# Stick-breaking attention: both heads' key blocks in one step, their products side by side

### What does this kernel compute?

```python
def stick_breaking_attention(q, k, v):
    """A[t,s] = beta[t,s] * prod_{s<j<t} (1 - beta[t,j]), s < t."""
    scale = dh ** -0.5
    ...
    z = jnp.einsum('bqhd,bkhd->bhqk', qb, kb).astype(jnp.float32) * scale
    mask = s_idx[None, :] < t_idx[:, None]
    log_beta = jax.nn.log_sigmoid(z)
    log_keep = jnp.where(mask, jax.nn.log_sigmoid(-z), 0.0)
    after = lax.cumsum(log_keep, axis=3, reverse=True) - log_keep
    att = jnp.where(mask, jnp.exp(log_beta + after), 0.0)
    outs.append(jnp.einsum('bhqk,bkhd->bqhd', att.astype(v.dtype), vb))
    ...
y_sb = stick_breaking_attention(q, k, v) * jax.nn.silu(sb_gate)
```

### Which lines change?

One step takes both heads of a key block, so that a unit has 8 steps. The scores of the two heads are issued piece by piece in turn, and so are the output products; the sums stay one head after the other. The first product into each half of O starts its accumulation, and the products with zeros are gone. The values have a buffer of their own and are turned within the first step, behind the scores. The fill is dealt out in two lists of parts for each step, behind the scores and behind the sums, with a rest at the end of the unit. The queries are scaled by 1/8 when the stage before parks them, in place of a VectorE pass at the start of each unit.

```diff
-        (func, bias), (park, first, stride) = self.kinds[i], self.places[i]
+        (func, bias, *scale), (park, first, stride) = self.kinds[i], self.places[i]
...
+        if scale:
+            kw["scale"] = scale[0]
...
-    units, nt = 4, 4
-    steps = [(b, sub) for b in reversed(range(NCH)) for sub in range(2)]
-    NS = len(steps)
+    units, nt, NB = 4, 4, NCH
+    NS = 2 * NB
+    BEHIND_Z, BEHIND_SUMS, LAST = [4, 4, 5, 6, 7, 8, 9, 10], [3, 3, 4, 4, 5, 5, 5, 6], 8
...
-        diag = st.sb("diag", [P, 2, C])
-        zeros = st.sb("zeros", [P, 512])
+        diag, vT = st.sb("diag", [P, 2, C]), st.sb("vT", [P, T])
...
-        parts = 16 * fill.n // NS
-        vT = later[:, 0, :]
+        at_z = [sum(BEHIND_Z[:m]) + sum(BEHIND_SUMS[:m]) for m in range(NB)]
+        at_sums = [at_z[m] + BEHIND_Z[m] for m in range(NB)]
+        at_last = at_sums[-1] + BEHIND_SUMS[-1]
+        assert at_last + LAST == 16 * fill.n
...
+                sp.wait_ge(S["v_turned"], u)
+                load(vT[:, :], v_loaded, at[2])
...
-                sp.wait_ge(S["att_ready"], u * NS)
-                load(vT, v_loaded, at[2])
...
+            def out(u, m):
+                lo = first_key(m)
+                pe.wait_ge(S["diag_ready"], u * NS + (2 * m + 2))
+                for sub in range(2):
+                    ins = pe.matmul(O[rows(sub), lo:lo + C], v[:, NB - 1 - m, rows(sub)], diag[:, sub, :],
+                                    start=(lo + C) % 512 == 0, stop=True, skip_group_check=True)
+                    if m == 0:
+                        ins.then_inc(S["out_done"], 1)
+                pieces = spans(lo + C)
+                for n, (a, b) in enumerate(pieces):
+                    for sub in range(2):
+                        ins = pe.matmul(O[rows(sub), a:b], v[:, NB - 1 - m, rows(sub)], att[:, sub, a:b],
+                                        start=False, stop=True, skip_group_check=True)
+                        if n == len(pieces) - 1:
+                            ins.then_inc(S["out_done"], 1)
             with pe.Fori(0, units) as u:
...
+                pe.wait_ge(q_loaded, u * 16 + 16)
                 pe.wait_ge(k_loaded, u * 16 + 16)
-                pe.wait_ge(S["q_scaled"], u + 1)
-                for n in range(NS + 2):
...
-                        b, sub = steps[n]
...
-                        fill.advance(pe, u, n * parts, (n + 1) * parts)
...
+                for m in range(NB):
+                    lo = first_key(m)
+                    if m:
+                        pe.wait_ge(S["att_expd"], u * NS + 2 * m)
+                    pieces = spans(lo)
+                    for n, (a, b) in enumerate(pieces):
+                        for sub in range(2):
+                            ins = pe.matmul(Z[sub][:, a:b], k[rows(sub), lo:lo + C], q[rows(sub), a:b], start=True, stop=True)
+                            if n == len(pieces) - 1:
+                                ins.then_inc(S["z_done"], 1)
+                    fill.advance(pe, u, at_z[m], at_sums[m])
+                    if m == 0:
+                        pe.wait_ge(S["unit_free"], u + 1)
+                        pe.wait_ge(v_loaded, u * 16 + 16)
+                        for c in range(NCH):
+                            ins = pe.transpose(O[:, c * C:c * C + C], vT[:, c * C:c * C + C], core.ident[:, :])
+                        ins.then_inc(S["v_turned"], 1)
+                    elif m == 1:
+                        pe.wait_ge(S["v_kept"], u + 1)
+                    if m:
+                        out(u, m - 1)
+                    for sub in range(2):
+                        pe.wait_ge(S["keep_ready"], u * NS + (2 * m + sub + 1))
+                        for a, b in pieces:
+                            ins = pe.matmul(Z[sub][:, a:b], core.triangle[:, :], keep[:, sub, a:b],
                                             start=False, stop=True, skip_group_check=True)
...
+                        for a, b in spans(lo + C):
+                            ins = pe.matmul(Z[sub][:, a:b], core.ones[:, :], later[:, sub, a:b],
                                             start=False, stop=True, skip_group_check=True)
                         ins.then_inc(S["sum_done"], 1)
...
-                                pe.matmul(O[rows(sub), lo:hi], vb, zeros[:, :], start=True, stop=True)
...
+                    fill.advance(pe, u, at_sums[m], at_sums[m] + BEHIND_SUMS[m])
+                out(u, NB - 1)
+                fill.advance(pe, u, at_last, 16 * fill.n)
...
+                kept = 0
+                for m in range(NB):
+                    lo = first_key(m)
+                    for sub in range(2):
+                        act.wait_ge(S["mag_ready"], u * NS + (2 * m + sub + 1))
+                        a = soft[:, sub, lo:T]
                         step(act.activation(a, a, ACT.Exp))
                         act.activation(a, a, ACT.Ln, bias=1.0).then_inc(S["softened"], 1)
...
+                    if m == 0:
+                        act.wait_ge(S["v_turned"], u + 1)
+                        act.activation(v[:, :, :], chunks(O), ACT.Copy).then_inc(S["v_kept"], 1)
+                    while 8 * kept + 8 <= at_sums[m]:
+                        fill.keep(act, u, kept)
+                        kept += 1
+                    for sub in range(2):
+                        act.wait_ge(S["sum_done"], u * NS + (2 * m + sub + 1))
+                        if m:
+                            act.wait_ge(S["out_done"], u * NS + (2 * m + sub - 1))
+                        act.activation(att[:, sub, lo:T], Z[sub][:, lo:T], ACT.Exp).then_inc(S["att_expd"], 1)
+                    while 8 * kept + 8 <= at_sums[m] + BEHIND_SUMS[m]:
+                        fill.keep(act, u, kept)
+                        kept += 1
+                while kept < 2 * fill.n:
+                    fill.keep(act, u, kept)
+                    kept += 1
...
-            dve.memset(zeros[:, :], 0.0)
...
-                dve.tensor_scalar(q[:, :], q[:, :], 64 ** -0.5, None, ALU.mult).then_inc(S["q_scaled"], 1)
...
+                def add_up(m):
+                    lo = first_key(m)
+                    for sub in range(2):
+                        dve.wait_ge(S["sum_done"], u * NS + (2 * m + sub + 1))
+                        if m:
+                            dve.tensor_tensor(later[:, sub, lo + C:T], later[:, sub, lo + C:T], keep[:, sub, lo + C:T], ALU.add)
+                        dve.tensor_copy(later[:, sub, lo:lo + C], keep[:, sub, lo:lo + C])
+                def take_diag(m):
+                    lo = first_key(m)
+                    for sub in range(2):
+                        wait_alone(dve, S["att_expd"], u * NS + (2 * m + sub + 1), S["passed"])
+                        dve.copy_predicated(diag[:, sub, :], core.strict[:, :].bitcast(U32), att[:, sub, lo:lo + C]) \
+                            .then_inc(S["diag_ready"], 1)
+                for m in range(NB):
+                    lo = first_key(m)
+                    if m:
+                        add_up(m - 1)
+                        take_diag(m - 1)
+                    for sub in range(2):
+                        dve.wait_ge(S["z_done"], u * NS + (2 * m + sub + 1))
                         step(dve.tensor_scalar(neg[:, sub, lo:T], Z[sub][:, lo:T], -1.0, None, ALU.mult))
                         dve.tensor_tensor(soft[:, sub, lo:T], Z[sub][:, lo:T], neg[:, sub, lo:T], ALU.min) \
                             .then_inc(S["mag_ready"], 1)
...
+                    for sub in range(2):
+                        dve.wait_ge(S["softened"], u * NS + (2 * m + sub + 1))
                         step(dve.scalar_tensor_tensor(keep[:, sub, lo:T], neg[:, sub, lo:T], 0.0, soft[:, sub, lo:T],
                                                       ALU.min, ALU.subtract))
                         dve.tensor_tensor(keep[:, sub, lo:lo + C], keep[:, sub, lo:lo + C], core.strict[:, :], ALU.mult) \
                             .then_inc(S["keep_ready"], 1)
...
+                take_diag(NB - 1)
...
-        fill = Fill(core, st, stream, 3, RW_UNIT, nt, [(ACT.Sigmoid, None)] * ng + [(ACT.Copy, None)] * 3 + [(ACT.Silu, None)],
+        fill = Fill(core, st, stream, 3, RW_UNIT, nt, [(ACT.Sigmoid, None)] * ng + [(ACT.Copy, None, 64 ** -0.5)] + [(ACT.Copy, None)] * 2 + [(ACT.Silu, None)],
```

More of the change, by code:

```diff
@@ L2311, in stick_breaking_branch @@
         neg, soft, keep, later, att = (st.sb(n, [P, 2, T]) for n in ("neg", "soft", "keep", "later", "att"))
-        diag = st.sb("diag", [P, 2, C])
-        zeros = st.sb("zeros", [P, 512])
+        diag, vT = st.sb("diag", [P, 2, C]), st.sb("vT", [P, T])
         S = {n: st.sem(n) for n in (
-            "unit_free", "v_turned", "v_kept", "q_scaled", "z_done", "mag_ready", "softened", "keep_ready",
-            "sum_done", "att_expd", "att_ready", "out_done", "dve_step", "act_step")}
+            "unit_free", "v_turned", "v_kept", "z_done", "mag_ready", "softened", "keep_ready",
```

(30 more changed lines are left out.)

### What does the profiler show before the change?

How to read it: one execution, slowest core, us unless ns; L and a number is a source line. 1 busy time by engine, 2 the same in 40 slices (tenths; PEclk the granted TensorE clock), 3 DMA queues, 4 the chain that set the end, 5 groups by cost and what they waited for, 6 DMA issues and landing times. The chain is left out here.

```text
span 5150.8 us, 57076 instructions
## 1 busy us (share of the span) xinstructions
PE 4800.4 (93%) x22904; PEld 3742.1 (73%) x22904; DVE 2375.7 (46%) x2451; ACT 1187.3 (23%) x1436; POOL 1124.3 (22%) x580
## 2 busy tenths in 40 slices
PE   7999888989999999998989999999999899999998
PEld 5887776768787787777667777877778555557666
DVE  6554555351303122899554424223252344547854
ACT  3223222111111111221211212112121122224512
POOL 2222113122222131000223312222132111112231
PEclk8999997789999999999999999899999999998999
DMA  3111213121111121222332101011010211115541
GB/s 113 55 56 52 75 65 121 49 78 43 64 41 66 43 64 48 71 83 86 131 107 81 48 18 62 17 40 41 20 64 17 74 58 58 63 45 199 191 171 58
DMA packets 115604, 365.27 MB, mean 71 GB/s; under 512 B 12916, under 2 KB 14468, under 8 KB 115272
## 3 DMA queue, kind: packets, MB, share of 16 engines
q1 hardware_dynamic: 83104, 297.15, 17.0%
q10 hardware_dynamic: 32296, 65.11, 3.4%
HBM read 267.62 MB, written 94.58 MB: 70 GB/s over the span
## 5 line engine op out<-in xcount | busy, mean ns | idle before, releaser
L385 POOL CAST b_w_hi<-b_w 128x1024 fp32r<-128x1024 f32 x246 | 279.9, 1138 | 3583.8 <-PE ps L465 2736.0
L465 PE MATMUL ps<-b_hi,b_w_hi 128*128 128x512 f32 x1920 | 779.6, 406 | 65.6 <-DVE b_w_lo L400 15.4
L465 PE MATMUL ps<-b_lo,b_w_hi 128*128 128x512 f32 x1920 | 757.0, 394 | 0.0
L465 PE MATMUL ps<-b_hi,b_w_lo 128*128 128x512 f32 x1920 | 756.9, 394 | 0.0
L387 POOL TENSOR_TENSOR b_w_lo<-b_w,b_w_hi 128x1024 fp32r<-128x1024 f32 x246 | 638.4, 2595 | 19.7
L465 PE MATMUL ps<-h_hT_hi,b_w_hi 128*128 128x512 f32 x1216 | 521.4, 429 | 12.9 <-PEq L95 5.1
L465 PE MATMUL ps<-h_hT_lo,b_w_hi 128*128 128x512 f32 x1216 | 490.1, 403 | 0.0
L465 PE MATMUL ps<-h_hT_hi,b_w_lo 128*128 128x512 f32 x1216 | 488.7, 402 | 0.0
L465 PEld LDWEIGHTS ps<-b_hi,b_w_hi 128*128 128x128 f32 x1920 | 365.6, 190 | 166.3 <-issue 61.8
L465 PEld LDWEIGHTS ps<-b_lo,b_w_hi 128*128 128x128 f32 x1920 | 366.6, 191 | 82.2 <-issue 9.3
L465 PEld LDWEIGHTS ps<-b_hi,b_w_lo 128*128 128x128 f32 x1920 | 365.9, 191 | 78.2
(11 more groups left out here) (631 smaller groups left out, 7725.1 us busy)
## 6 DMA issues: line engine op xcount, KB each, us to landing
b_w<-in_w SPq DMA_DIRECT2D x277, 512.0 KB, 3.7
scratch_x_park<-xT SPq DMA_DIRECT2D x24, 512.0 KB, 4.3
xT<-scratch_x_park SPq DMA_DIRECT2D x16, 512.0 KB, 6.7
scratch_gate_park<-ret_fill_out ACTq DMA_DIRECT2D x32, 256.0 KB, 2.0
scratch_o_park<-ret_o ACTq DMA_DIRECT2D x16, 512.0 KB, 3.9
scratch_gate_park<-rw_fill_out ACTq DMA_DIRECT2D x32, 256.0 KB, 2.0
scratch_sb_park<-rw_fill_out ACTq DMA_DIRECT2D x32, 256.0 KB, 2.0
scratch_xz_park<-sb_fill_out ACTq DMA_DIRECT2D x32, 256.0 KB, 2.0
```

What stands on the lines that cost most here:

```text
L385: pool.tensor_copy(hi, w).then_inc(self.rounded, 1)
L465: ins = pe.matmul(out[:, t], w, y, start=start, stop=stop)
```

### How long did it take before?

| | |
|---|---|
| time, median of 3 runs (lowest to highest) | 5144.88 us (5137.48 to 5150.03) |
| the profiled execution: span from first to last instruction | 5150.8 us |
| TensorE products, busy | 4800.4 us, 93% |
| VectorE, ScalarE, GpSimd, busy | 46%, 23%, 22% |
| DMA, mean | 71 GB/s |
| the stick-breaking stage | 4056 to 4626 us |

### Did it help?

The kernel now needs 1.7% less time.

| | before | after |
|---|---|---|
| time, median (lowest to highest) | 5146.85 us (5137.48 to 5150.03, 4 runs) | 5054.40 us (5049.27 to 5062.00, 4 runs) |
| ratio, 95% interval | | 0.9825 (0.9808 to 0.9841) |
| profiled execution: its own time, and its span | span 5150.8 us | 5049.27 us, span 5047.5 us |
| the stage, from its first product to the first product of the next stage's gates | 609.6 us | 517.9 us |

The kernel is 92 us faster by the medians, and the stage alone is 92 us shorter. The stage is taken here to the gates of the next one, so it includes the projection products that run behind the last unit, some 40 us that the stretch from 4056 to 4626 us leaves out.

What follows compares the result with a forecast made beforehand. TensorE was taken to set the stick-breaking stage's time, busy 559 of 570 us. Savings of 15 + 45 + 7 less 5 gave 62 us off 5144.9, so 5083 us, between 5056 and 5113 us.

Steps and rivals of the forecast that it cites:

- in order: Scores and outputs in the stick-breaking stage: neighbouring heads' products overlap only partly, 3 slots instead of 4, saving 45 us.
- The zeros: Stick-breaking stage, TensorE: the 32 passes of products with zeros go, saving 15 us.
- The loads: Start of each unit: transposes no longer wait for the load of v, saving about 7 of 21.5 us.
- New waits: Short first steps: VectorE does the second head's passes before the first head's keep, so TensorE waits, some 5 us lost.
- The queries: Scaling the queries while they are parked was claimed to be off the path, with no time counted.
- The strongest way to the other side: Full-length fp32 neighbours don't overlap and 32 steps wait 1.4 us for keep: 5168 us; chance of slower 0.03.

### Why the direction was right and the size too small

The forecast was 5083 us, 62 us off the time before, within 5056 to 5113 us. Measured were 5054.4 us, 92 us off: the right way, and 1.6 us under the lower end of the range.

**Main cause.** The two heads' scores and the two heads' output products each use half of TensorE's array, and with nothing else between them the two halves work at the same time. Together they take 74.3 us in the stage instead of 146.6 us: 72 of the 92 us. With one fill part put between the heads' scores and all else kept, the scores went from 37.8 back to 75.0 us and the kernel to 5092.3 us; with one between the heads' outputs these went from 36.5 back to 71.6 us and the kernel to 5098.1 us.

**The step that failed.** The prediction saw that neighbours overlap, but had them "in order", the two passes of one product following each other on one half, so that "a run of 2 products then takes 3 slots instead of 4, of 4 products 5 instead of 8", and took 45 us from that. In place of it the halves don't wait for each other's order. Eight passes of both heads take 1.77 us, as four passes of one head did, and with all of the first head's pieces ahead of the second's in the program the first pieces of both scores still start within 0.02 us of each other. That kernel took 5062.4 us, with nearly the same ratio to the kernel before as the change (0.9826 and 0.9825), and its stage 521.7 us. This term was sized 45 and measured 72 us, and that is most of the 30 us that were missed. The example that it was read from, four passes of 64 columns in 0.34 us, could have told the two readings apart. Narrow cuts of the trace before show its passes in two pairs (start, length, passes):

```profile
3680.19 0.28 PE L3156 MATMUL ps<-rw_U,rw_tok 128*64 128x64 f32 x2
3680.30 0.23 PE L3156 MATMUL ps<-rw_U,rw_tok 128*64 128x64 f32 x2
```

In order, one pass would have begun first, then two, then one.

**The zeros** were put at 15 us. The timeline gives 14.1 us; left out alone they shortened the stage by 13.9 us and the kernel by 11 us (6 to 17).

**The loads.** About 7 us were expected from a unit that no longer begins with the wait for v. The waits of the later units, 5.1 us, are gone, and the stage's opening wait fell from 16.4 to 14.6 us: 6.9 us together.

**New waits** were put at 5 us: VectorE would do the second head's passes ahead of the first head's keep, and the fill would not cover that in the short first steps. The wait of the sums for keep is 6.4 us, so the size was near, but by luck. The first two steps of a unit don't wait at all. The waits are 1.4 us in each unit's third step and 0.2 us in its sixth, and both stand behind a VectorE pass that took far longer than others of its kind, at the same time as a GpSimd pass. In the sixth step it is the first head's keep pass over 768 columns, 3.08 us where others took 0.95. In the third step it is the short pass that masks keep's 128 diagonal columns:

```profile
4067.35 2.55 POOL L387 TENSOR_TENSOR b_w_lo<-b_w,b_w_hi 128x1024 fp32r<-128x1024 f32 x1
4067.71 2.33 DVE L2491 TENSOR_TENSOR sb_keep<-sb_keep,consts_masks 128x128 f32<-128x128 f32 x1
4070.10 0.91 PE L2410 MATMUL ps<-sb_keep,consts_mats 128*128 128x384 f32 x2 [1.40 <-DVE sb_keep L2491]
```

Of the 64 mask passes in the stage, the 12 that overlap a GpSimd pass of this kind took 1.0 to 2.3 us, and the 52 others 0.29 us. At 0.29 us this one would have ended 2.04 us sooner, which is more than the wait of 1.40 us. That the GpSimd pass is the cause is read from the trace and was not tried by a run.

The kernel before had waits of its own, 3.1 us for the diagonal and 1.5 us for att, which went, and which the sum had not set against it. So the net of these waits is a loss of 1.8 us.

**The queries**, scaled while they are parked, were called off the path. TensorE's one wait at the start is for the load of k, and in later units it doesn't wait there at all; what the scaling alone brings was not tried.

The strongest way to the other side, neighbours that don't overlap and 1.4 us of waiting in each of 32 steps, did not come about: the overlap was full, and a wait of 1.4 us stands in 4 steps of 32, not for the reason that was feared.

### What carries over to other kernels?

Where TensorE is busy throughout, look for products that use half of its rows or half of its columns and are kept apart by others; brought together in pairs of opposite halves, two cost what one did (here 74.3 us in place of 146.6). The order within such a group mattered little here (3.3 us), but one fill part of three full-width products between the heads undid all of it. To size such a change, compare the union of the passes with the mean of one. If an example in the trace is to decide between a partial and a full overlap, look at the starts of its single passes and not only at when the last one ends.

### What did the runs show of the hardware?

The two halves start out of program order. With all of the first head's score pieces ahead of the second's in the program, the second head's piece of 384 columns began at 4252.69 us, 0.01 us behind the first head's, although the first head's piece of 512 columns, which began at 4253.42 us, stands ahead of it. The Trainium skill, TensorE: Matmul & The Clock Gate, Part 3, calls products "strict FIFO, no reordering" in their starts; this trace differs, and the measured starts decide. The Trainium skill, TensorEngine Tiling (Array Packing), Key Properties, says that different tiles can load weights and multiply in parallel; the trace agrees, with 1.77 us for eight passes of two heads, as for four of one. The running ahead has a limit: with three products of the first head ahead of it, the second head's first product began 0.28 us late, and the outputs took 39.8 us instead of 36.5.

VectorE passes over two SBUF buffers took longer in this stage where they ran at the same time as GpSimd's pass that makes `b_w_lo`, the low part of a weight tile. In the kernel before, the keep pass over 896 columns took 1.09 us in one step of each unit and 1.99 us in another, where GpSimd had begun its pass 1.35 us earlier. After the change it took 3.26 us in one step of each unit, right behind the start of GpSimd's pass, and 1.08 us in the other. These are rows of the timeline, before and then after:

```profile
4305.47 2.39 POOL L387 TENSOR_TENSOR b_w_lo<-b_w,b_w_hi 128x1024 fp32r<-128x1024 f32 x1
4306.82 1.99 DVE L2452 SCALAR_TENSOR_TENSOR sb_keep<-sb_neg,sb_soft 128x896 f32<-128x896 f32 x1 [2.01 <-ACT sb_soft L2420]
```

```profile
4247.08 2.35 POOL L387 TENSOR_TENSOR b_w_lo<-b_w,b_w_hi 128x1024 fp32r<-128x1024 f32 x1
4247.12 3.26 DVE L2489 SCALAR_TENSOR_TENSOR sb_keep<-sb_neg,sb_soft 128x896 f32<-128x896 f32 x1
```

The extra 2.17 us are about the 2.32 us for which GpSimd's pass still ran, and the extra 0.90 us before are near its 1.04 us. No run was made to test that the one held up the other. In this step it cost TensorE nothing, as fill was there to do; in each unit's third step the 1.4 us wait of the sums for keep stood behind such a pass.
